# A two-part transformer stack: modulation chunks placed anew, and the head pairs' copies in sliding attention moved to VectorE

**Profiler page.** One profiled execution on the slowest core, in us unless ns is written; L12 is line 12 of the kernel. 1 busy time (PEld: TensorE's weight loads), 2 busy tenths in 40 slices (PEclk: granted clock), 3 DMA queues, 4 the chain that ended last, 5 costly groups with the idle time before them and its releaser, 6 DMA issues.

```text
span 1917.6 us, 46548 instructions
## 1 busy us (share of the span) xinstructions
PE 1830.1 (95%) x21210; PEld 1590.2 (83%) x21210; DVE 926.3 (48%) x1652; ACT 371.6 (19%) x723; POOL 24.5 (1%) x24
## 2 busy tenths in 40 slices
PE   5999989999999989989999999999999999999999
PEld 3688667999998678668999998657888998888899
DVE  3678867100004878776100004675777561133355
ACT  3012242100003022332100004163211110021110
POOL 0000200000000000200000000000000000000000
PEclk8999999999999999989999999999999999999999
DMA  9994546799995872654899995211888553444330
GB/s 358 339 383 167 184 178 255 269 390 422 420 413 212 294 274 87 220 208 190 327 397 423 423 405 180 77 45 52 306 300 296 206 181 132 142 139 158 132 111 24
DMA packets 180605, 465.91 MB, mean 243 GB/s; under 512 B 5152, under 2 KB 55936, under 8 KB 172288
## 3 DMA queue, kind: packets, MB, share of 16 engines
q1 hardware_dynamic: 180192, 463.83, 64.7%
q10 hardware_dynamic: 288, 0.26, 0.1%
HBM read 463.03 MB, written 1.05 MB: 242 GB/s over the span
## 4 chain that ended last, share of the span: by engine, by line
PE 85%; DVE 9%; ACT 3%; issue 1%; SPq 1%; DMA 1%; ACTq 0%; DVEq 0%
PE pair L403 83%; DVE AR L1594 2%; DVE XH L1594 1%; PE pair L1061 1%; DMA ring<-in_w_in 1%; SPq L294 1%; DVE AR L1840 1%; DVE RST L1656 1%; ACT AR L1309 0%; DVE AR L1850 0%; PE pair L917 0%; DVE AR L1854 0%; ACT AR L1348 0%; DVE XH L1841 0%; DVE AR L1894 0%
## 5 line engine op out<-in xcount | busy, mean ns | idle before, releaser
L403 PE MATMUL pair<-XH,ring 128*128 128x256 f32 (+1 forms) x3328 | 741.6, 383 | 6.0 <-ACT XH L1210 2.1
L403 PEld LDWEIGHTS pair<-XH,ring 128*128 128x128 f32 (+1 forms) x3328 | 621.6, 188 | 115.8 <-issue 23.4
L403 PE MATMUL pair<-AR,ring 128*64 128x88 f32 (+2 forms) x14336 | 699.4, 249 | 17.4 <-issue 8.7
L403 PEld LDWEIGHTS pair<-AR,ring 128*64 128x64 f32 (+1 forms) x14336 | 669.6, 140 | 42.0 <-issue 20.3
L2093 DVE TENSOR_TENSOR AR<-AR,pair 128x352 f32<-128x352 f32 x32 | 16.7, 521 | 398.0 <-PE pair L403 398.0
L1594 DVE SCALAR_TENSOR_TENSOR AR<-ring,CACT,AR 128x512 f32<-128x512 f32 x238 | 178.9, 752 | 8.5
L403 PE MATMUL pair<-AR 128*64 128x128 f32 (+3 forms) x1600 | 132.7, 293 | 9.8 <-ACT AR L1481 3.3
L403 PEld LDWEIGHTS pair<-AR 128*64 128x64 f32 (+3 forms) x1600 | 106.2, 146 | 19.6 <-issue 6.4
L2299 DVE SCALAR_TENSOR_TENSOR AR<-pair,VEC,AR 128x255 f32<-128x255 f32 x88 | 41.9, 476 | 94.1 <-ACT AR L1506 94.1
L1413 ACT ACTIVATE AR<-pair 128x352 f32 (+1 forms) x64 | 26.3, 464 | 299.3 <-PE pair L403 299.3
L1594 DVE SCALAR_TENSOR_TENSOR XH<-ring,CACT,XH 128x512 f32<-128x512 f32 x98 | 79.9, 815 | 3.5
(11 more groups left out here) (272 smaller groups left out, 1170.8 us busy)
## 6 DMA issues: line engine op xcount, KB each, us to landing
ring<-in_ada_w SPq DMA_DIRECT2D x48, 2048.0 KB, 13.1
ring<-in_w_gate SPq DMA_DIRECT2D x32, 2048.0 KB, 10.9
ring<-in_w_up SPq DMA_DIRECT2D x32, 2048.0 KB, 11.5
ring<-in_w_down SPq DMA_DIRECT2D x32, 2048.0 KB, 11.7
ring<-in_ffn_w_up SPq DMA_DIRECT2D x44, 1024.0 KB, 7.7
ring<-in_w_in SPq DMA_DIRECT2D x18, 2048.0 KB, 14.0
ring<-in_ffn_w_down SPq DMA_DIRECT2D x8, 2048.0 KB, 9.0
ring<-in_sc_w_in SPq DMA_DIRECT2D x6, 2048.0 KB, 8.0
```

The costliest lines, as they stand in the source:

```text
L403: return pe.matmul(o, lhsT, rhs, start=start, stop=stop, **kw)
```

**Old kernel.**

- time, median of 3 runs: 1918.91 us (1917.45 to 1919.41)
- profiled execution, its own time: 1919.39 us
- its span: 1917.6 us
- TensorE (PE) / VectorE (DVE) / ScalarE (ACT) busy: 1830.1 / 926.3 / 371.6 us
- mean granted TensorE clock: 0.987
- second layer's projections, 600 to 732 us: PE / DVE busy: 123.56 / 102.29 of 132 us
- second layer's bb, wo0, wo1, 838 to 890 us: PE / DVE busy, clock: 45.07 / 39.81 of 52 us, 0.90
- sliding attention, 1260 to 1300 us: PE / DVE / ACT busy: 40.00 / 32.43 / 30.92 of 40 us
- second FFN's first up products, 1640 to 1700 us: PE / DVE busy: 57.51 / 17.35 of 60 us

**Task.**

```python
# first block, layer l (w_in: 1024 x 4768, in ten pieces of columns)
mod = silu(c) @ ada_w[l] + ada_b[l]                # 1024 x 6144, six vectors of 1024
h = rmsnorm(x, norm1_g[l]) * (1 + sc1) + sh1
x = x + g1 * token_mix(h, ...)                     # projections, HGRN2 and MLA branches, w_br_a, w_br_b, w_out
h = rmsnorm(x, norm2_g[l]) * (1 + sc2) + sh2
x = x + g2 * grouped_moe(h, ...)                   # 16 experts

# second block, layer i
sh1, sc1, g1, sh2, sc2, g2 = adaln(c_2, ada_w_2[i], ada_b_2[i])
csh1, csc1, ... = adaln(c_ctx_2, ada_w_2[0], ...)  # layer 0 only: a second vector through the same weights
h = h + g1 * mixer(modulate(rms_norm(h, ...), sh1, sc1), ...)   # layer 0: sliding-window attention, 16 heads of 64
                                                                # layer 1: a short convolution
h = h + g2 * conv_ffn(modulate(rms_norm(h, ...), sh2, sc2))     # (silu(dwconv(a @ w_up)) * ...) @ w_down, 2816 wide
```

**Change tried.** It moves modulation chunks and one kind of copy. Number of chunks at each place, before and after:

| | hq | hi | hg | lat1 | lat2 | gt0 | gt1 | kv | bb | wo0 | wo1 |
|---|---|---|---|---|---|---|---|---|---|---|---|
| layer 0 before | 0 | 2 | 2 | 2 | 2 | 1 | 1 | 2 | 1 | 2 | 2 |
| layer 0 after | 0 | 2 | 2 | 2 | 2 | 1 | 1 | 2 | 2 | 2 | 2 |
| layer 1 before | 1 | 2 | 1* | 1* | 1* | 1* | 1 | 2 | 1 | 2 | 2 |
| layer 1 after | 1* | 1* | 1* | 1* | 1 | 1 | 1 | 2 | 1 | 1 | 1 |

\* a chunk that is summed for two vectors. The first FFN keeps 2 chunks ahead of its first up product and 1 at each of the ten others, but begins with (1, 0, 10) and (1, 0, 11); the second FFN, which had none, gets (1, 1, 10) and (1, 1, 11) at its second and third up products. The number of chunks is the same in all.

In sliding attention the copies of a head pair's output (128 x 256) from PSUM to SBUF go from ScalarE to VectorE, where they stand between the normalising of unit u and the maximum of unit u + 2; only the last stays on ScalarE.

```diff
--- before.py
+++ after.py
@@ -86,26 +86,24 @@
 def plan():
 
     order, before = [("ada", m) for m in FIRST_ADA], {}
-    early = (0, 1, 2, 3, 8, 9, 4, 5, 6)
-    jobs = [[(0, 0, k) for k in range(4, 12)] + [(0, 1, k) for k in early],
-            [(0, 1, k) for k in (7, 10, 11)] + [(1, 0, k) for k in range(12)]]
-    counts = [(0, 0, 2, 2, 2, 2, 1, 1, 0, 0), (0, 1, 2, 1, 1, 1, 1, 1, 0, 0)]
-    late = dict(bb=1, wo0=2, wo1=2)
+    jobs = [[(0, 0, k) for k in range(4, 12)] + [(0, 1, k) for k in range(10)],
+            [(1, 0, k) for k in range(4)] + [(0, 1, 10), (0, 1, 11)] + [(1, 0, k) for k in range(4, 10)]]
     for l in range(DEPTH):
         for n, name in enumerate(PROJ):
-            before[name, l] = [jobs[l].pop(0) for _ in range(counts[l][n])]
+            count = 0 if n in (0, 8, 9) or (l, n) == (0, 1) else (2 if l == 0 and n < 6 else 1)
+            before[name, l] = [jobs[l].pop(0) for _ in range(count)]
             order += [("ada", m) for m in before[name, l]] + [(name, l)]
         before["kv", l] = [jobs[l].pop(0) for _ in range(2)]
         order += [("qu", l)] + [("ada", m) for m in before["kv", l]] + [("kv", l), ("ba", l)]
         for name in LATE:
-            before[name, l] = [jobs[l].pop(0) for _ in range(late[name])]
+            before[name, l] = [jobs[l].pop(0) for _ in range(2 - l)]
             order += [("ada", m) for m in before[name, l]] + [(name, l)]
         order += [("moe", l)] + [("", l)] * 47
     order += [("wqkv", k) for k in range(3)] + [("wwo", k) for k in range(2)]
-    job = [(1, 1, k) for k in range(12)]
+    job = [(1, 0, 10), (1, 0, 11)] + [(1, 1, k) for k in range(12)]
     for l in range(DEPTH):
         for k in range(11):
-            before[f"up{k}", l] = [job.pop(0) for _ in range(2 if k == 0 else 1)] if l == 0 else []
+            before[f"up{k}", l] = [job.pop(0) for _ in range((2 if k == 0 else 1) if l == 0 else k in (1, 2))]
             order += [("ada", m) for m in before[f"up{k}", l]] + [(f"up{k}", l)]
         order += [(f"down{k}", l) for k in range(6)]
         if l == 0:
@@ -233,7 +231,7 @@
             return 2 if (a, l) == (1, 0) and k < 4 else 1
 
         def acc_of(a, l, k, w):
-            base = 14 if (a, l) == (1, 1) else 10
+            base = 14 if (a, l) == (1, 1) or (a, l) == (1, 0) and k > 9 else 10
             which = w if n_vec(a, l, k) == 2 else k % 2
             if (a, l, k) in KV_ADA:
                 return XH[:, 2048 + 512 * which:2560 + 512 * which]
@@ -1480,12 +1478,9 @@
                     act.wait_ge(s["ot_ready"], u - 1)
                 A(blk(14 + u % 2), PC, ACT.Copy).then_inc(s["pt_ready"], 1)
 
-                if u % 2 == 0 and u:
-                    t = u // 2 - 1
-                    act.wait_ge(s["ot_ready"], 2 * t + 2)
-                    A(OT[:, t, :], PD[:, 512 * (t % 2):512 * (t % 2) + S], ACT.Copy).then_inc(s["ot_copied"], 1)
                 if u + 2 < 16:
                     wsoft(u + 2)
+            act.wait_ge(s["ot_copied"], 7)
             act.wait_ge(s["ot_ready"], 16)
             A(OT[:, 7, :], PD[:, 512:512 + S], ACT.Copy).then_inc(s["ot_copied"], 1)
 
@@ -2165,8 +2160,13 @@
 
             wmax(0)
             wmax(1)
+            OT = AR[:, 8 * 1024:10 * 1024].rearrange("p (t n) -> p t n", t=8)
             for u in range(16):
                 wnormed(u)
+                if u % 2 == 0 and u:
+                    t = u // 2 - 1
+                    V.wait_ge(s["ot_ready"], 2 * t + 2)
+                    V.tensor_copy(OT[:, t, :], PD[:, 512 * (t % 2):512 * (t % 2) + S]).then_inc(s["ot_copied"], 1)
                 if u + 2 < 16:
                     wmax(u + 2)
 
@@ -2304,8 +2304,8 @@
                     V.wait_ge(s["cv_conv"], 2 * (22 * l + j) + 2)
                     V.tensor_tensor(A[:, j, :], tmp[:, 0, 0:N], tmp[:, 1, 0:N], ALU.mult).then_inc(s["ff_act"], 1)
                 if l == 0:
-                    coef(1, 1, 0, (1, 1, 11))
-                    coef(1, 1, 1, (1, 1, 11))
+                    coef(1, 1, 0, (1, 1, 9))
+                    coef(1, 1, 1, (1, 1, 9))
                 token_sums(l, 2)
                 for n_ in (1, 2):
                     weight_sums(l, n_)
```

**Forecast.** TensorE was taken to bound the kernel (95% busy), waiting for VectorE's modulation chunks where the change acts. Terms: -5.4 - 8.5 - 0.2 + 0.6 + 0.9 + 0.6 = -12.0 us, 1906.9 us; predicted 1907 us, range 1902 to 1912.

**Outcome.** The edit hardly moved the run time (-0.34%).

The changed kernel takes 1912.85 us (median of 9 runs, 1910.99 to 1915.52) against 1918.68 us of the kernel before (9 runs): ratio 0.9966, 95% interval 0.9957 to 0.9974. It is 5.8 us faster, just under half of the 12.0 us forecast. The profiled execution spans 1910.4 us, 7.2 us less than before.

A forecast was written before the change was run, and what follows sets the result against it.

The forecast's parts named there:

- The second layer's projections: Layer 1, hq to gt0: new TensorE waits ahead of hq and hi, 5.72 us wait ahead of gt0 gone; net 5.4 us less.
- wo0: Layer 1's wo0: one chunk fewer shortens waits of 4.29 and 1.82 us, products near 14.08 us; 8.5 less, 0.2 for fewer turns.
- The first layer: Layer 0: second bb chunk falls into VectorE's idle 7.06 us; TensorE starts bb 4 us later, end 0.6 us later.
- The second FFN: Second FFN: two added turns of 0.43 us cost 0.9 us; its sums are hidden.
- Sliding attention: Sliding attention: VectorE 81% busy, a 0.4 us copy waiting for a later product leaves hardly any slack; 0.6 us more.
- The rival of the forecast: Waits ahead of hq and hi lower the clock over four projections, 10.8 us, giving 1919 us; chance of within 0.2%: 0.05.

**Why the prediction was wrong: half of the forecast gain was lost to the place of TensorE's code.**

The forecast was 12.0 us less and faster by over 0.2%. The kernel became faster, by 5.8 us (1912.85 against 1918.68 us, ratio 0.9966), and the time lay 0.85 us above the range of 1902 to 1912 us.

- **The step that failed, and the main cause of the shortfall.** The sum put the stage behind the second layer's mixer, the experts, at nothing, on the silent assumption that what runs there takes the same time. The instructions are the same, but not their place in TensorE's program: the change has eight source matmuls less ahead of them (32 instructions, as the profile records each as two matmuls and two weight loads), so that a page of code, 256 instructions, ends 13 recorded matmuls behind the branch into the experts. TensorE stands still for 2.20 us there, then runs its next 243 matmuls in 11.02 us, 1.6 us more than at full clock (the granted clock was 0.83 on average from 898 to 908 us), and the gaps in the first pass of the loop over the experts sum to 6.39 us instead of 3.58. The stage takes 284.28 us instead of 277.97. With 8 matmuls put into a branch that is never taken, so that only this place went back, the changed kernel took 1905.38 us, ratio 0.9937 to the kernel before: 12 us less, the forecast (the interval, 0.9924 to 0.9950, is 9.6 to 14.6 us less, so it does not confirm the small terms). The kernel before with its experts' code moved likewise to the bad place took 1926.22 us, 8.4 us more than without (ratio 1.0039). By stage the two placings are apart in all six profiled executions: 277.76 to 278.69 us in the three with the code at its old place, 283.50 to 284.28 in the three with a page end 13, 14 or 62 matmuls behind the branch.
- **What the gaps wait for.** In five of these traces the first pass has 31 such gaps, and each ends 1.20 to 1.61 us after a packet of the instruction queue q8 has landed (six in the changed kernel: the packet of 896.94 to 898.20 us and the gap's end at 899.40, that of 929.19 to 930.12 and the gap's end at 931.40, and so on). So not only the gap behind the branch but the later ones too are waits for code. That they are longer at some places of the code than at others is measured; why is not shown.
- **The second layer's projections (forecast 5.4 us less).** Right. New waits of 1.42 and 2.72 us came ahead of hq and hi, the wait of 5.72 us ahead of gt0 went, and gt0's products fell from 15.09 to 14.08 us: 5.7 us less at the end of gt0, taken from the start of hf. The forecast's own pieces (5.72 and 1.01 us less, 1.9 more) give only 4.8; the stretch from the start of lat2's products to that of gt0's shrank by 6.57 us, so by 0.85 more than the wait, partly by fewer matmuls for turns.
- **wo0 (forecast 8.5 us less, 0.2 for the turns).** Right. The waits of 4.29 and 1.82 us became 0.85 us and the products fell from 16.77 to 14.05 us: 8.6 us less from the start of bb to the end of wo0, and 0.2 less in wo1.
- **The first layer (forecast 0.6 us more).** Over-sized. The second bb chunk made TensorE wait 3.75 us where VectorE had been idle 7.06 us, but VectorE's chain sets the end: from bb's turn to the experts 78.24 us instead of 78.10, 0.1 us more.
- **The first layer's experts (not in the forecast).** 1.9 us more in the profiled execution, with gaps of 7.1 us against 5.1. In the three executions profiled with the changed order these gaps sum to 7.14, 5.43 and 7.43 us at one and the same place of the code, in three with the order of before to 5.14, 6.90 and 5.66. The two ranges overlap, so no effect of the change is shown here, and one of a microsecond is not excluded.
- **The second FFN (forecast 0.9 us more).** 1.16 us more from attention's output product to the end, with two turns of 0.43 us in it. About right; a few tenths in one pair of executions say no more.
- **Sliding attention (forecast 0.6 us more).** 130.57 us against 130.49, and the kernel before with these copies alone gave a ratio of 0.9996 (0.9987 to 1.0005): nothing. The term was too large: VectorE waited 0.80 us for the product ahead of a copy and then took 0.43 us for it, and TensorE still had no new gap.
- **The rival of the forecast.** It feared that the new waits ahead of hq and hi would lower TensorE's clock for four projections, 10.8 us. In the profiled execution of the changed kernel the granted clock was 1.00 over layer 1's projections, and each group of 64 matmuls took 14.08 to 14.11 us. It was not wholly empty: with 40 matmuls in the branch that isn't taken, where this stretch has the same instructions and the same waits, hi's 32 matmuls took 15.70 us instead of 14.00, one projection and 1.7 us, and the groups of 64 behind it took 14.08 again.

The Trainium skill, page "Runtime: NRT & Kernel Launch", section "Instruction fetch mechanics", says that each engine's instructions are refilled in blocks of 16 KiB (256 instructions), that the fetch ahead is sequential, and that a taken branch to code outside the current window of two blocks stalls the engine. The traces agree on the size: in the kernel before, queue q8 of the kind "instruction" moved 97 packets with 1.59 MB, 16.4 KB each, and the gaps stand 127 to 128 matmuls with as many weight loads apart. They show the stall behind a branch in a form of its own: TensorE ran the first 13, 14 or 62 matmuls behind the branch and stood still for the block after them. For the loop the measurement decides against a window of two: one pass is 768 recorded matmuls, six blocks, and behind the first pass 4621 recorded matmuls ran in 175.69 us without a gap. The page calls the cost of crossing a block "mostly hidden"; here the measurement decides, and it is 3.6 to 8.2 us in the first pass of one loop, beside weights that took 80.8% of 16 DMA engines' time in the changed kernel, and up to 2.25 us behind a branch.

**What to carry to other kernels.**

When a change adds or removes instructions on an engine ahead of a branch or a loop, price the code behind it too: an otherwise equal stage can move by 6 us. Look in the trace for gaps put down to "issue" at a constant number of instructions; if they move when dead instructions are put into a branch that isn't taken, they are waits for code. Padding shows what another place would cost, but try more than one: here 8 matmuls brought the changed kernel from 1912.85 to 1905.38 us, and 40 to 1915.39. And compare stages by their own durations, from the start of one product to that of the next, before asking why the sum is off: here that pointed at once to a stage that the change doesn't touch.

**What the runs showed of the hardware.**

**Code comes 3.0 us after the first product behind the branch.** Time from the first expert product to the end of the first gap: 2.94 us with a page end behind 13 matmuls, 3.07 behind 14, 3.01 behind 62. The work done in between (0.74, 0.82, 2.64 us) is taken off the wait (2.20, 2.25, 0.38 us), and where a page ended at about the start of the experts' code, so that the next end came some 125 matmuls or 5 us later, there was no gap. The DMA queues were nearly quiet then: 4 GB/s in the 10 us around the first product of the changed kernel. The packet itself had landed 1.20, 1.45 and 1.44 us before the gap's end.

**A loop's code is read in its first pass.** Transfers of the kernel after by queue, from the first expert product through the loop's first pass (896 to 968 us):

```profile
q1 hardware_dynamic: 2913, 22.29, 80.8%
q8 instruction: 12, 0.20, 1.0%
```

In the next 140 us, with passes of the same loop, q8 moves nothing; a second queue of this kind, q14, moves two packets:

```profile
q1 hardware_dynamic: 7626, 58.64, 101.2%
q14 instruction: 2, 0.02, 0.0%
```

In the kernel before, q8 moved 11 packets in the 66 us from the first expert product and one in the next 140. The gaps go with the fetches: in the changed kernel with 8 matmuls in the branch that isn't taken, the 4621 recorded matmuls behind the last gap ran in 175.69 us without another. The profile doesn't name the engine of q8's packets; that they are TensorE's code is inferred from their size and from the 31 gaps that each end 1.20 to 1.61 us after one of them has landed.

**A gap of 2.2 us can cost more than itself.** Granted clock of the kernel after in the 10 us around the first product and in the next 10 us, then of the changed kernel with 8 matmuls in that branch, in the first 10 us of its experts (columns: PE, PEld, DVE, ACT and POOL busy, PEclk, DMA share, GB/s):

```profile
888.00:898.00 10.00, 9.07 (x47) 8.38 (x47) 6.93 (x19) 3.54 (x5) 0.00 (x0) 1.00 0.02 4
898.00:908.00 10.00, 8.60 (x186) 8.60 (x187) 1.19 (x4) 0.60 (x2) 0.00 (x0) 0.83 0.15 41
```

```profile
894.00:904.00 10.00, 10.00 (x251) 9.77 (x252) 2.29 (x6) 2.34 (x3) 0.00 (x0) 1.00 0.36 125
```

The clock averages 0.83, so part of that stretch ran at 1.2 GHz. The gap of 2.72 us ahead of hi left the 32 matmuls behind it at 14.00 us, so the length of a gap alone doesn't decide it.

**One and the same gap can cost clock in one execution and none in another.** Behind the wait of 2.72 us ahead of hi, the 32 matmuls took 14.00 us in the changed kernel and 15.70 us in the one with 40 matmuls in the branch; behind the wait of 2.21 us of the kernel before they took 14.00 us, and 15.70 us with 56 matmuls in the branch. The granted clock was 0.92 from 630 to 652 us in the two slow ones and 1.00 from 638 to 652 us in the changed kernel. Up to hi these kernels run the same instructions two by two, so a product time taken from one trace has this much play.
